# A reordered opening of a two-layer hybrid mixer: normalised x made ahead, two engines scaling, three w_in blocks loaded before the shift weights

## What was changed

- The w_in columns are put in another order: the second block now holds ckv 1, the key and the pooled channels, the third the four gates of the attention.
- GpSimd issues four scale pieces before the second half of the first block (two before), and the third block ahead of the eight shift pieces; the load of w_uq goes behind that of the fourth block.
- In the opening VectorE makes x over rms (`xr`, f32) for blocks 2 to 7 as soon as the statistics are there; then ScalarE scales the first half of the tokens and VectorE the second. TensorE runs extra matmuls whose results are not used (`busy`, `busy_zeros`) between its pieces.
- In layer 0 the key and the pooled channels are copied raw from PSUM, and their bias is added later (`px_shift`, `rope_key` with `raw`); all eight shift steps come behind thirteen tiles, in a row, and then both biases. The gates of the first four gate tiles come between the two halves of the squares.
- Four gate tiles, not the pooled channels, stand between the bias and the norms of layer 0, and the q tiles begin after four tiles of the fourth block, two steps per tile. Layer 1 takes the steps in an order that fits the new blocks.

```diff
 WIN_LOADS = [
     (0, 512, [("cq", 0, 0), ("cq", 1, 128), ("cq", 2, 256), ("ckv", 0, 384)]),
-    (512, 512, [("ckv", 1, 512), ("gm", 0, 640), ("gm", 1, 768), ("gm", 2, 896)]),
-    (1024, 512, [("kr", 0, 1024), ("gm", 3, 1152), ("px", 0, 1280)]),
+    (512, 512, [("ckv", 1, 512), ("kr", 0, 640), ("px", 0, 768)]),
+    (1024, 512, [("gm", 0, 1024), ("gm", 1, 1152), ("gm", 2, 1280), ("gm", 3, 1408)]),
...
         steps = [("win",) + tile for tile in OPENING]
-        steps += [("win", "ckv", 0, 1), ("win", "ckv", 1, 0), ("win", "ckv", 1, 1), ("shift", 0)]
-        for i in range(6):
-            steps += [("win", "gm", i // 2, i % 2), ("shift", i + 1)]
-        steps += [("shift", 7), ("bias", (0, 1)), ("bias", (2,))]
-        steps += [("win", "kr", 0, 0), ("win", "kr", 0, 1), ("win", "gm", 3, 0), ("win", "gm", 3, 1), ("latent",)]
-        steps += [("nq", 0), ("nq", 1), ("nkv", 0), ("nkv", 1), ("norms",)] + [("kn", h, 0) for h in range(3)]
+        steps += [("win", "ckv", 0, 1), ("win", "ckv", 1, 0), ("win", "ckv", 1, 1), ("win", "kr", 0, 0), ("win", "kr", 0, 1)]
+        steps += [("px", jp) for jp in range(4)] + [("win", "gm", i // 2, i % 2) for i in range(4)]
+        steps += [("shift", k) for k in range(8)] + [("bias", (0, 1)), ("bias", (2,)), ("latent",)]
+        steps += [("win", "gm", i // 2, i % 2) for i in range(4, 8)]
+        steps += [("nq", 0), ("nq", 1), ("nkv", 0), ("nkv", 1), ("norms",)] + [("kn", h, 0) for h in range(4)]
     else:
...
-                for _ in range(1 + n % 2):
+                for _ in range((0 if n < 3 else 2) if l == 0 else 1 + n % 2):
                     if prep:
                         steps.append(prep.pop(0))
+                for _ in range(1 + n % 2):
                     if conv:
                         steps.append(conv.pop(0))
...
+                def busy(n):
+                    for _ in range(n):
+                        e.matmul(psG[6][:, 0:256], ones[:, :], ones[:, 0:1].broadcast_to([128, 256]), start=True, stop=True)
+                def busy_zeros(n):
...
+                first_scale(0)
+                busy(6)
+                first_scale(1)
+                busy(4)
+                chunk(0)
+                first_scale(2)
+                chunk(1)
+                first_scale(3)
+                chunk(2)
+                chunk(3)
+                first_scale(4)
+                busy_zeros(6)
+                first_scale(5)
+                for k in range(4, 8):
+                    chunk(k)
+                    if k < 6:
                         first_scale(k + 2)
...
-            for i in range(8):
-                e.matmul(psG[6], ones[:, :], sqx[1][:, i, :], start=True, stop=True)
+            for i in range(12):
+                e.matmul(psG[6], ones[:, :], ones[:, 0:1].broadcast_to([128, 512]), start=True, stop=True)
...
# ScalarE, layer 0
-                    if step == ("bias", (0, 1)):
+                    if step == ("bias", (2,)):
                         for half in range(2):
                             for kind, idx in (("cq", 0), ("cq", 1), ("cq", 2), ("ckv", 0), ("ckv", 1)):
                                 latent_square(0, kind, idx, half)
+                            for i in range(4) if half == 0 else ():
+                                gate(0, "gm", i // 2, i % 2)
...
+            for k in range(2, 8):
+                for s, v in at("act", ("xr", k), ("gs", 0, k)):
+                    e.wait_ge(s, v)
+                e.activation(out=hT[:, k, hsl(0)], in_=xr[k][:, 0:512], func=AF.Identity,
+                             scale=gs[:, 0, k:k + 1]).then_inc(sig("a_h", ("h", 0, k, 0)), 1)
...
# VectorE
+            def px_shift():
+                for jp in range(4):
...
+                    e.tensor_tensor(out=pxtok[:, cols], in0=pxraw[:, cols], in1=pxb, op=ALU.add).then_inc(
+                        sig("d_win", ("px out", 0, jp)), 1)
...
+            def normed(k):
...
+                e.tensor_tensor(out=xr[k], in0=xT[:, k, :], in1=rs[0], op=ALU.mult).then_inc(sig("d_xn", ("xr", k)), 1)
+            normed(2)
             for k in range(8):
                 first_scale(k)
...
+                    e.tensor_scalar(out=hT[:, k, hsl(1)], in0=xr[k][:, 512:1024], scalar1=gs[:, 0, k:k + 1], scalar2=None,
+                                    op0=ALU.mult).then_inc(sig("d_h", ("h", 0, k, 1)), 1)
+                for kk in {2: (3,), 3: (4, 5), 4: (6,), 5: (7,)}.get(k, ()):
+                    normed(kk)
...
                     elif step[0] == "latent":
+                        px_shift()
+                        rope_key(0, 0)
+                        rope_key(0, 1)
                         latent_shift()
...
# GpSimd
-            for k in range(2):
+            for k in range(4):
                 first_scale(k)
...
                     load_win(0, 1, None)
+                    load_win(0, 2, None)
                     for k in range(8):
                         first_shift(k)
-                    load_win(0, 2, None)
                     load_kv(0)
-                    load_q(0)
...
                     if step == ("win", "ckv", 0, 1):
                         load_win(l, 3, ("win used", l, 0))
+                        if l == 0:
+                            load_q(0)
```

More of the change, by code:

```diff
@@ L82, in stage_steps @@
         steps = [("win",) + tile for tile in OPENING]
-        steps += [("win", "ckv", 0, 1), ("win", "ckv", 1, 0), ("win", "ckv", 1, 1), ("shift", 0)]
-        for i in range(6):
-            steps += [("win", "gm", i // 2, i % 2), ("shift", i + 1)]
-        steps += [("shift", 7), ("bias", (0, 1)), ("bias", (2,))]
-        steps += [("win", "kr", 0, 0), ("win", "kr", 0, 1), ("win", "gm", 3, 0), ("win", "gm", 3, 1), ("latent",)]
-        steps += [("nq", 0), ("nq", 1), ("nkv", 0), ("nkv", 1), ("norms",)] + [("kn", h, 0) for h in range(3)]
+        steps += [("win", "ckv", 0, 1), ("win", "ckv", 1, 0), ("win", "ckv", 1, 1), ("win", "kr", 0, 0), ("win", "kr", 0, 1)]
[3 more added lines that the diff above has]
+        steps += [("nq", 0), ("nq", 1), ("nkv", 0), ("nkv", 1), ("norms",)] + [("kn", h, 0) for h in range(4)]
     else:
         steps = [("win", "cq", 0, 0), ("xst", 1), ("win", "cq", 1, 0), ("xn", 1)]
[L91 to L96, removed]
+        steps += [("win", kind, idx, 0) for kind, idx in (("cq", 2), ("ckv", 0), ("ckv", 1), ("kr", 0))]
+        steps += [("win", kind, idx, 1) for kind, idx in (("cq", 0), ("cq", 1), ("cq", 2), ("ckv", 0), ("ckv", 1), ("kr", 0))]
+        steps += [("nq", 0), ("nq", 1), ("nkv", 0), ("nkv", 1), ("px", 0), ("px", 1), ("norms",)]
+        steps += [("px", 2), ("kn", 0, 0), ("px", 3), ("kn", 1, 0)]
+        for i in range(8):
+            steps.append(("win", "gm", i // 2, i % 2))
+            if i in (1, 3):
+                steps.append(("kn", 2 + i // 2, 0))
     prep = []
@@ L295, in build_once @@
         mshift = [t[:, 0:1024] for t in (*knT, *qnT)]
+        xr32 = mixT[:, :, :].rearrange("p a b -> p (a b)").bitcast(F32)
+        xr = {k: xr32[:, (k - 2) * 1024:(k - 1) * 1024] for k in range(2, 6)}
+        xr.update({k: work[:, W_SQ + (k - 6) * 1024:W_SQ + (k - 5) * 1024] for k in (6, 7)})
+        pxraw = work[:, W_RS:W_RS + 2048]
+        krraw = work[:, W_KR:W_KR + 1024]
         pxb = qnT[3][:, :].bitcast(F32)
@@ L359, in first_shift @@
                 if k == 0:
-                    _, free = banks.take(("shift",), bank=7)
+                    _, free = banks.take(("shift",))
                     for s, v in at("pe", free, "scb"):
                         e.wait_ge(s, v)
+                b = banks.of["shift",]
                 for s, v in at("pe", ("wmod", 0, k)):
@@ L373, in col_bias @@
                 name = ("bias", loads)
-                b, free = banks.take(name, bank={(0, 1): 1, (2,): 7}.get(loads))
+                b, free = banks.take(name)
                 for s, v in at("pe", free, "shiftb"):
@@ L395, in opening, with chunk @@
             def opening():
-                first_scale(0)
-                first_scale(1)
-                for k in range(8):
+                def busy(n):
+                    for _ in range(n):
+                        e.matmul(psG[6][:, 0:256], ones[:, :], ones[:, 0:1].broadcast_to([128, 256]), start=True, stop=True)
+                def busy_zeros(n):
+                    for s, v in at("pe", "zero pw"):
+                        e.wait_ge(s, v)
+                    for _ in range(n):
+                        e.matmul(psG[0][:, 0:256], pwpad[1][:, 0, :], ones[:, 0:1].broadcast_to([128, 256]),
+                                 start=False, stop=False)
+                def chunk(k):
                     for i, (kind, idx, half) in enumerate(OPENING):
@@ L461, in win @@
                 if l == 0:
-                    bank = {("ckv", 0, 1): 7, ("gm", 2, 1): 0, ("kr", 0, 0): 1}.get((kind, idx, half))
+                    bank = {("ckv", 0, 1): 7}.get((kind, idx, half))
                 b, free = banks.take((kind, l, idx, half), bank=bank)
@@ L575, in stage @@
```

(80 more changed lines are left out.)

6 lines of the change are left out of this document (3 added, 3 removed).

## What the kernel has to compute

```python
# per layer (DEPTH = 2, D_MODEL = 1024); 1024 tokens per core
def mixer_layer(x, mod, g_norm, w_in, g_q, w_uq, g_kv, w_ukv, pool_w, pool_s, conv_w, w_out, ctx=None, rope=None):
    shift, scale, gate = jnp.split(mod, 3, axis=-1)              # mod = silu(c) @ w_mod + b_mod
    h = rmsnorm(x, g_norm) * (1.0 + scale[:, None]) + shift[:, None]
    u = h @ w_in
    cq, ckv_raw, kr, g_mla, px, g_pool, cb, cc, ch, g_conv = jnp.split(u, offs, axis=-1)
    q = (rmsnorm(cq, g_q) @ w_uq).reshape(B, L, MLA_HEADS, QK_DIM)
    ckv = rmsnorm(ckv_raw, g_kv)
    ...                                                          # rotary on q and kr
    attn = mla_attention(q_nope, q_rope, k_nope, kr_all, v)      # k_nope, v = ckv_all @ w_ukv
    pool = pool_mix(px, pool_w, pool_s)
    conv = cb * short_conv(cc * ch, conv_w)
    mixed = jnp.concatenate([silu(g_mla) * attn, silu(g_pool) * pool, silu(g_conv) * conv], axis=-1)
    return x + gate[:, None] * (mixed @ w_out), ckv, kr
```

## The kernel as it stood

| | |
|---|---|
| time, median of 3 runs (lowest to highest) | 486.22 us (485.52 to 487.28) |
| the profiled execution: its own time, span | 484.19 us, 482.6 us (slowest core; cores 478.1 to 482.6) |
| busy share: TensorE, VectorE, ScalarE, GpSimd | 92%, 65%, 53%, 21% |
| granted TensorE clock, mean of the slowest core | 0.982 |

### Profiler output for the unedited kernel

The page is one execution under the profiler, slowest core; times in us unless marked ns, Lnnn a source line. Parts: engine busy times, 40 slices in busy tenths (PEclk is TensorE's granted clock), DMA queues, the critical chain, the costliest instruction groups (busy, mean ns, idle before and its releaser), DMA issues.

```text
span 482.6 us, 9280 instructions; the slowest of 8 cores (478.1 to 482.6 us)
## 1 busy us (share of the span) xinstructions
PE 445.2 (92%) x3004; PEld 238.7 (49%) x3004; DVE 315.7 (65%) x515; ACT 254.0 (53%) x393; POOL 101.0 (21%) x198
## 2 busy tenths in 40 slices
PE   1779979999999899999999899999998999999991
PEld 0224545545443456565554345644443566665680
DVE  2359118857575988897436718657575999895476
ACT  3500067431427877886337966131337888885351
POOL 0630020611517122223400000000424122221000
PEclk9989979999999999999999999999999999999996
DMA  6999999997459999999799544234059999998036
GB/s 166 246 171 171 168 182 174 160 191 121 68 88 133 184 193 197 179 188 191 99 155 170 113 88 87 50 103 89 0 91 150 172 185 182 187 179 149 1 131 219
DMA packets 118943, 69.66 MB, mean 144 GB/s; under 512 B 104412, under 2 KB 107100, under 8 KB 117232
## 3 DMA queue, kind: packets, MB, share of 16 engines
q0 software_dynamic: 11760, 32.29, 42.3%
q1 hardware_dynamic: 107136, 36.77, 38.4%
HBM read 69.35 MB, written 6.82 MB: 158 GB/s over the span
## 4 chain that ended last, share of the span: by engine, by line
PE 67%; DMA 16%; DVE 4%; SPq 4%; issue 3%; ACT 2%; POOL 2%; DVEq 0%; ACTq 0%; POOLq 0%
PE psS L470 17%; DMA ring<-w_in 12%; PE psO L614 7%; PE psS L627 7%; PE psS L588 6%; PE psS L593 6%; PE psO L470 5%; PE psS L547 3%; SPq L1522 3%; DMA work<-work 2%; DMA xT_s<-xT 2%; PE psS L500 2%; PE psS L539 2%; PE psS L326 1%; DVE xT_s L1209 1%
## 5 line engine op out<-in xcount | busy, mean ns | idle before, releaser
L1165 DVE TENSOR_SCALAR_CACHE_REDUCE work<-psS 128x1536 f32<-128x1536 f32 x64 | 111.9, 1755 | 18.7 <-PE psS L593 8.4
L470 PE MATMUL psS<-hT,ring 128*128 128x512 bf16 x432 | 102.2, 385 | 1.6 <-DMA ring<-w_in 1.6
L833 ACT ACTIVATE work<-work,lowest 128x1536 bf16<-128x1536 f32 x52 | 81.4, 1568 | 5.4 <-DVE work L1165 5.0
L588 PE MATMUL psS<-knT,qnT 128*128 128x512 bf16 x192 | 72.8, 379 | 4.0 <-ACT hT L823 1.9
L593 PE MATMUL psS<-krall,qrT 68*128 68x512 bf16 x192 | 73.0, 380 | 0.0
L470 PEld LDWEIGHTS psS<-hT,ring 128*128 128x128 bf16 x432 | 41.6, 99 | 51.5 <-issue 5.5
L614 PE MATMUL psO<-work,hT 128*128 128x256 bf16 x384 | 47.1, 273 | 1.4 <-DMA work<-work 1.2
L614 PEld LDWEIGHTS psO<-work,hT 128*128 128x128 bf16 x384 | 37.0, 97 | 14.3 <-issue 4.4
L627 PE MATMUL psS<-mixT,ring 128*128 128x512 bf16 x176 | 39.6, 380 | 0.1
L1408 POOL TENSOR_TENSOR work<-work,mixT 128x256 f32<-128x256 f32 x32 | 21.5, 671 | 78.7 <-ACT work L840 78.7
L790 ACT ACTIVATE mixT<-psS,bias 128x512 bf16<-128x512 f32 x13 | 8.5, 689 | 49.0 <-DVE bias L928 39.4
(11 more groups left out here) (204 smaller groups left out, 696.1 us busy)
## 6 DMA issues: line engine op xcount, KB each, us to landing
ring<-w_in POOLq DMA_DIRECT2D x9, 1024.0 KB, 16.5
xT_s<-xT SPq DMA_DIRECT2D x8, 512.0 KB, 10.3
ring<-w_out POOLq DMA_DIRECT2D x4, 1024.0 KB, 9.8
work<-w_mod POOLq DMA_DIRECT2D x13, 256.0 KB, 10.3
mslot<-w_mod POOLq DMA_DIRECT2D x13, 256.0 KB, 14.3
ring<-w_in POOLq DMA_DIRECT2D x4, 512.0 KB, 11.0
ckvT_out<-work SPq DMA_DIRECT2D x4, 512.0 KB, 5.1
ring<-w_mod POOLq DMA_DIRECT2D x8, 256.0 KB, 11.6
```

What stands on the lines that cost most here:

```text
L470: ins = e.matmul(psG[b], slot[:, k * w + off:k * w + off + 128], hT[:, k, hsl(half)], start=(k == 0), stop=(k == 7))
L588: e.matmul(psG[b], qnT[h][:, t * 128:(t + 1) * 128], knT[h][:, c * 512:(c + 1) * 512], start=True, stop=False)
L833: e.activation(out=prob[u % 5], in_=ssb[u % 2], func=AF.Exp, scale=-1.0, bias=lowest[:, u % 4:u % 4 + 1], accum_out=sums[:, u % 4:u % 4 + ...
L1165: e.tensor_scalar(out=ssb[u % 2], in0=psS[u % 2][:, :], scalar1=1.0, scalar2=None, op0=ALU.mult, op1=ALU.min, accum_out=lowest[:, u % 4:u ...
```

## On the chip

New time over old: 1.0241, so slower.

| | before | after |
|---|---|---|
| time, median | 486.56 us | 498.15 us |
| ratio, 95% interval | | 1.0241 [1.0203, 1.028] |
| profiled execution: its own time, span | 484.19, 482.6 us | 497.73, 496.1 us |
| spans of the eight cores | 478.1 to 482.6 us | 488.0 to 496.1 us |

A forecast was written before the change was run, and what follows sets the result against it. Transfers were taken to bound the kernel until the last opening weights land at about 66 us. TensorE's gain of 6 us, mostly taken back by ScalarE, left about 2.3 us: 483.9 us, range 480.5 to 487.3.

The forecast's parts named there:

- The landing of the shift weights: Before layer 0's shift: the shift weights, now last, land at about 66 us; the bias reaches ScalarE near 71.3 us.
- The opening 2 us shorter: Opening of the kernel: no longer paced by one engine, it ends perhaps 2 us earlier.
- ScalarE's squares, gates and norms as the price of the late bias: Layer 0 after the bias: squares and gates take 12.1 us, then normalisation; fourth block's bias about 85.5 to 86.7 us.
- "After it" TensorE has less to do, and ScalarE takes most of it back: After the last landing: TensorE alone reaches the fourth block's bias near 82 us, gaining 6; with ScalarE, net about 2.3 us.
- Later phases and the second layer keep their work: Everything behind the changed part of layer 0: its work stays the same; no size of its own given.
- The strongest way to the other side: Layer 0, bias to norm of q, about 20 us: shift 4 us later or lower clock gives near 488 us; slower 0.18.

## Review

### Why the prediction was wrong

The forecast was 483.9 us, 2.3 us faster; measured were 498.15 us. The main cause: the change makes the bias of the first two w_in blocks late, and that bias is the last reader of their ring slots. The loads of the fourth and fifth block are issued from 73.6 instead of 64.9 us on (medians of the cores), the transfer queue runs empty (on the slowest core from 72 to 78 us: DMA share 0.04, before 1.03), and what is queued behind lands late; the attention of layer 0 starts 7.5 us later. Beside it, a running counter that stands ten higher puts the output projection into a PSUM bank that the last scores still hold: 2 us in each layer. With both undone, the order of loads and steps (shift weights ahead of the third block, shift behind nine tiles, four gate tiles behind the biases) and the bank in which the projection begins, the kernel took 1.000 [0.9975, 1.0025] times the time before.

- **The landing of the shift weights.** The forecast had them land at about 66 us, with the work moved ahead of them done by then, and the bias at ScalarE near 71.3 us. Both were some 2 to 3 us later by the medians of the cores: the last shift weights landed at 68.2 us, the last shift matmul started at 69.75 us (by the forecast about 67.5: 66 us and 64 matmuls of 24 ns; before 62.0), and the bias reached ScalarE at 74.4 us (before 64.7). On the slowest core the tiles run without a wait to 71.6 us, and no core shows a wait for a shift weight: TensorE's own work sets the shift there. The forecast's count of that work (three tiles beyond nine, less a key pair) was one tile too high: between the opening and the shift stand nine tiles, as before, and the four pieces of the pooled channels.
- **The opening 2 us shorter.** It ended at 45.4 instead of 44.65 us. 0.8 us later instead of 2 us sooner is enough to explain the 2 us by which the shift missed its forecast. With that order and that bank undone the new opening took 16.1 us from its first to its last matmul and the old one, put back, 18.3 us (17.2 in the kernel before); yet the time was 487.05 us with the old one against 487.21 us, so the opening is worth nothing that the runs show.
- **ScalarE's squares, gates and norms as the price of the late bias.** That term was nearly right in size: from the first square to the bias of the fourth block 14.2 to 15.4 us were forecast, and 14.6 were measured on the slowest core (77.31 to 91.89 us), 13.1 by the median. It was not right in kind, and the size is in part luck: the forecast had that bias wait for ScalarE with all banks held, but the slowest core has no wait for ScalarE there. It came out of a gap of 2.1 us in the middle of the third block's bias, in which it waited for nothing that the profile shows, with the granted clock at a mean of 0.55 (78 to 84 us) and needed 3.57 us for a gate tile that takes 1.8 us at the full clock. The other cores waited for ScalarE 0 to 2.2 us. So TensorE came to the fourth block's bias at 87.65 us by the median: before it was 87.05, and the forecast had 85.5 to 86.7.
- **"After it" TensorE has less to do, and ScalarE takes most of it back.** This is the step that failed. It priced the late bias for the engines that read it and forgot the transfers that wait for it. Up to the fourth block's bias the change lost 0.6 us, and 6.9 us more from there to the attention (medians of the cores). GpSimd's loads into the ring were held until 76.53 us on the slowest core, so the first of three pieces of modulation weights queued behind them came at 103.6 us. TensorE, in order, stood 2.9 to 5.7 us for it on every core, with q tiles ready behind it, and then had the granted clock at a mean of 0.72 (102 to 108 us, slowest core; 1.00 before). With those three pieces issued earlier and nothing else changed, the kernel took 494.69 us and the attention started 4.8 us sooner; with the order of loads and steps undone alone, it started at 153.4 us, as before the change, and the kernel took 493.32 us.
- **"Later phases and the second layer keep their work."** This failed too. They keep the work, but not the banks: 0.9 and 0.7 us from the last scores to the projection became 2.9 in both layers. With the projection's first bank as before and nothing else changed, the kernel took 494.70 us, 3.7 us less.
- **The strongest way to the other side** was named as a shift 4 us later or a fallen clock, at 488 us. Both came, in part: the shift was 2 us later than forecast by the median and 5.7 us on the slowest core, and the clock fell as told above. But what the late shift cost came through the queue, and with the banks it was 11.7 us, not the 1.5 us of that way.

What stays open: with the three pieces issued earlier and the projection's first bank as before, 2.9 us were left (489.65 us). TensorE's gap in the middle of the third block's bias, 1.2 to 5.1 us on all cores of that run (median 2.8), is the likeliest reason; it ends each time soon after a block of instructions has been transferred, but no run isolated it. Nor were the parts of the order (loads, gate tiles, ScalarE's sequence) taken apart: that the late pieces cost 3.7 us is shown, how the rest of the order's price is split is not. Undoing the order gives 5.8 us from the changed kernel and 8.0 us with the projection's bank undone; the first is uncertain by 3 us, and by the last matmul of the traces it is 6.4 and 6.0 us, so no difference between the two is shown.

### What to carry to other kernels

Before a step is moved later, list who waits for it, the transfers into its buffers too: a late last reader empties the queue, and the price appears tens of microseconds later at a load that nobody touched. Where buffers are handed out by a running counter, every tile added to the count or taken from it, and every setting back that is dropped, moves all that come after; compare the slots at the edges of the stages, where one engine hands over to another. And put a step that needs a transfer where an in-order engine has nothing ready behind it.

### What the runs showed of the hardware

A burst of one-column matmuls seems to outrun TensorE's own supply of instructions. In the third block's bias TensorE stopped after 13 of 32 matmuls, waiting for nothing that the profile shows: in the changed kernel on three cores for 0.4 to 2.1 us, with the projection's bank alone put back on four for 0.4 to 1.2 us, and on all eight, for 0.6 to 5.1 us, in the two runs with three more pieces in the queue. In all 23 cases it went on 1.3 to 1.7 us after the last packet of a 16 KB block of instructions. In the runs with the order undone TensorE has no such gap of over 0.3 us in layer 0's bias. The Trainium skill, "Runtime: NRT & Kernel Launch", section "Instruction fetch mechanics", says that instructions come in 16 KiB blocks through a DMA queue of their own and that fetching is hidden by the rate of issue. The blocks agree with this trace; that it is hidden does not, by up to 5.1 us, if the gap is what it seems to be.
